# Attention of group two: half-row exponentials, transposes one pair behind the scores, sums and outputs on GpSimd

**Trace summary.** How to read it: one execution, slowest core, us unless ns; L and a number is a source line. 1 busy time by engine, 2 the same in 40 slices (tenths; PEclk the granted TensorE clock), 3 DMA queues, 4 the chain that set the end, 5 groups by cost and what they waited for, 6 DMA issues and landing times.

```text
span 3256.5 us, 41937 instructions
## 1 busy us (share of the span) xinstructions
PE 3153.2 (97%) x15075; PEld 2625.2 (81%) x15075; DVE 2020.3 (62%) x3449; ACT 1298.7 (40%) x2213; POOL 798.8 (25%) x680
## 2 busy tenths in 40 slices
PE   8997999999999999999999999999999999999998
PEld 7875788888888888888887878888888888788886
DVE  6987358688807537599995862769767688510001
ACT  4336421533237431361112854128666178421111
POOL 3432200165774100011313520000211334111312
PEclk9998999999999999999999999999999999999999
DMA  7973856599993656535554046553555510545554
GB/s 240 299 246 127 306 192 220 201 290 289 290 296 126 235 205 216 213 149 193 192 194 181 14 173 228 207 195 116 220 194 194 200 53 21 187 168 194 194 194 162
DMA packets 178529, 635.98 MB, mean 195 GB/s; under 512 B 11357, under 2 KB 96905, under 8 KB 116776
## 3 DMA queue, kind: packets, MB, share of 16 engines
q1 hardware_dynamic: 164016, 583.05, 51.6%
q10 hardware_dynamic: 14328, 50.42, 4.0%
HBM read 474.04 MB, written 159.38 MB: 195 GB/s over the span
## 4 chain that ended last, share of the span: by engine, by line
PE 81%; ACT 4%; issue 2%; DVE 2%; POOL 1%; DMA 1%; DVEq 0%; ACTq 0%; POOLq 0%; SPq 0%
PE PS L1906 19%; PE PS L1857 15%; PE PS L1859 15%; PE PS L1858 15%; PE PS L2087 3%; PE PS L1956 2%; PE PS L1880 2%; PE PS L1957 2%; PE PS L1881 1%; PE PS L1882 1%; PE PS L1867 1%; PE PS L2109 1%; PE PS L2110 1%; ACT probs L1057 1%; PE PS L2140 1%
## 5 line engine op out<-in xcount | busy, mean ns | idle before, releaser
L1906 PE MATMUL PS<-WS,HT 128*128 128x512 f32 x2088 | 482.8, 391 | 3.2 <-POOL WS L594 3.2
L1906 PEld LDWEIGHTS PS<-WS,HT 128*128 128x128 f32 x2088 | 393.9, 189 | 85.7 <-issue 3.6
L1857 PE MATMUL PS<-HF,WS 128*128 128x512 f32 x1008 | 392.3, 389 | 1.1 <-POOL WS L594 1.0
L1452 DVE TENSOR_SCALAR_CACHE_REDUCE flags<-W,cand 128x640 uint8<-128x640 f32 (+9 forms) x272 | 372.5, 1369 | 32.4 <-DVE cand L1487 24.5
L1859 PE MATMUL PS<-HF,WS 128*128 128x512 f32 x1008 | 392.2, 389 | 0.0
L1858 PE MATMUL PS<-HF,WS 128*128 128x512 f32 x1008 | 392.2, 389 | 0.0
L594 POOL TENSOR_TENSOR WS<-RAW,WS 128x1024 fp32r<-128x1024 f32 x116 | 279.1, 2406 | 362.6 <-ACT WS L804 349.8
L1857 PE MATMUL PS<-HT,WS 128*128 128x512 f32 x816 | 322.0, 395 | 0.5 <-DVE HT L1272 0.3
L1859 PE MATMUL PS<-HT,WS 128*128 128x512 f32 x816 | 318.4, 390 | 0.0
L1858 PE MATMUL PS<-HT,WS 128*128 128x512 f32 x816 | 318.2, 390 | 0.0
L732 POOL TENSOR_TENSOR TMP<-TMP 128x512 f32<-128x512 f32 x88 | 116.6, 1325 | 792.7 <-ACT TMP L1183 792.5
(11 more groups left out here) (301 smaller groups left out, 6424.4 us busy)
## 6 DMA issues: line engine op xcount, KB each, us to landing
WS<-split_weights_scratch SPq DMA_DIRECT2D x234, 1024.0 KB, 4.8
split_weights_scratch<-WS SPq DMA_DIRECT2D x116, 1024.0 KB, 5.0
W<-split_weights_scratch SPq DMA_DIRECT2D x114, 1024.0 KB, 4.8
RAW<-in_w_in SPq DMA_DIRECT2D x34, 512.0 KB, 6.1
RAW<-in_w_ffn_gate SPq DMA_DIRECT2D x22, 512.0 KB, 6.3
RAW<-in_w_ffn_up SPq DMA_DIRECT2D x22, 512.0 KB, 6.4
RAW<-in_w_ffn_down SPq DMA_DIRECT2D x22, 512.0 KB, 5.7
gate_b_scratch<-TMP ACTq DMA_DIRECT2D x32, 256.0 KB, 5.3
```

The lines of the kernel that those rows point to most:

```text
L1452: step(nc.vector.tensor_scalar(flags[:, 0:n], keys(g, t, 0, n), cand[:, t:t + 1].bitcast(f32), 0.0, op, ALU.add, accum_out=count[:, t:t + 1]))
L1857: mm(PS[:, bank, :], wh, src[:, 0, k, :], start=k == 0, stop=False)
L1906: ins = mm(PS[:, 2 * t + half, :], lhs, split(c, w_part)[:, half * 512:(half + 1) * 512], start=first and part == 0 and w_part == 0, stop= ...
```

**Timings so far.**

| | before |
|---|---|
| median of three runs | 3254.82 us (3254.49 to 3256.01) |
| profiled execution, its own time | 3258.29 us |
| span of its profile | 3256.5 us |
| PE busy | 3153.2 us (97%) |
| VectorE (DVE) busy | 2020.3 us (62%) |
| ScalarE (ACT) busy | 1298.7 us (40%) |
| GpSimd (POOL) busy | 798.8 us (25%) |
| L2087, transposes of probabilities | 174.7 us busy, 1088 of them |
| L1057, share of the chain that ended last | 1% |

**Computes.**

```python
def block(xs):                      # one block of 128 queries, 8 heads of 64, one shared k and v
    start, qb, qib, wb = xs
    ...
    _, idx = lax.top_k(score, topk)             # 256 keys per query
    k_sel = gather(k, idx)
    v_sel = gather(v, idx)
    att = jnp.einsum('bqhd,bqkd->bhqk', qb, k_sel).astype(jnp.float32) * (HEAD_DIM ** -0.5)
    dist = (t[None, :, None] - idx).astype(jnp.float32)
    att = att - slopes[None, :, None, None] * dist[:, None]
    valid = (idx <= t[None, :, None])[:, None]
    att = jnp.where(valid, att, -jnp.inf)
    p = jax.nn.softmax(att, axis=-1).astype(v.dtype)
    return jnp.einsum('bhqk,bqkd->bqhd', p, v_sel)
```

**Change tried.** Two conditions change. In group two each exponential becomes two over half rows, two pairs of probability rows are held instead of four, the transposes follow the scores by one pair instead of two, the two half sums are added and the reciprocals spread on GpSimd, and the outputs are added and weighed on GpSimd out of one ScalarE copy of the whole result, instead of being added on VectorE and weighed on GpSimd. The first group stays as it was: its `halved(0)` is false, so `ways(0)` is still (4, 2).

```diff
         def ways(g):
 
-            return (4, 2) if g < 2 else (2, 1)
+            return (2, 1) if halved(g) else (4, 2)
...
         def halved(g):
 
-            return g >= 2
+            return g >= 1
```

**Estimate beforehand.** ScalarE was taken to pace group two's attention: about 79 us of work becomes some 86, taking 98 to 100 us at 86 to 88 per cent busy. With 17 us more, it predicted 3272 us, between 3261 and 3283.

**Outcome.** The kernel now needs 0.78% more time.

The changed kernel takes 3281.03 us (median of four runs, 3280.28 to 3282.89) against 3255.41 us: a ratio of 1.0078, with an interval of 1.0066 to 1.009. It is 25.6 us slower, inside the stated range of 3261 to 3283 and near its upper end. The profiled execution took 3281.01 us, its span 3279.2 us against 3256.5 us before.

What follows compares the result with a forecast made beforehand.

Steps and rivals of the forecast that it cites:

- The stage lies on the critical path: Group two's attention, about 1004 to 1085 us: its 81 us grow or shrink straight into the kernel's end.
- ScalarE paces the stage before, and gets 6 to 7 us more work: Group two's attention: ScalarE, about 79 us of work, gains net 9 us of durations, perhaps 6 to 7 after overlap.
- The shorter lag takes away slack: Group two's attention: transposes follow their exponential by one round of scores, ScalarE's copy waits for them; 98 to 100 us.
- 86 to 88%: Group two's attention: assumed busy share of ScalarE, at which its 86 us of work take 98 to 100 us.
- one round of scores and a copy: Group two's attention: a pair's transposes follow its exponential by one round of scores; ScalarE's next copy waits for those transposes.
- The way to the other side: Group two: early transposes leave nothing waiting, the second drain round (about 5 us) goes; about 3251 us; faster 0.05.
- GpSimd late now and then: Group two's attention: GpSimd, with sums, outputs and rows of the block before, may sometimes be late; no separate size given.

**Why the forecast held, and which term was too small.**

**Main cause.** The transposes of a pair of heads now follow its scores by one pair instead of two. With that, TensorE has nothing to do between a pair's scores and its exponential, and ScalarE nothing to copy until TensorE has transposed. In the last block TensorE stood idle 1.17 us and ScalarE 1.24 us in a pair. Over the stage TensorE stood idle ahead of the transposes 17.7 us waiting for exponentials, in 14 waits, where before there was none. The kernel before with the shorter lag and nothing else took 3276.89 us, 19.6 us more than before. The changed kernel with the lag of two restored, and four pairs held, took 3262.76 us, only 5.5 us more. With four pairs held and everything else of the change in place, a lag of one against a lag of two costs 17.2 us (3279.91 against 3262.76), out of 25.6 in all.

**The stage lies on the critical path: right.** It grew from 85.5 to 108.4 us, 22.9 us, and the whole span by 22.7 us. The output projection behind it lost 1.6 us more, with TensorE's granted clock at its lower level for 3.4 us, which the forecast did not have; the stage had begun 2.3 us earlier in that execution.

**ScalarE paces the stage before, and gets 6 to 7 us more work: right, 5.6 us.** It was busy 19.56 of 20 us, with TensorE nearly as full at 19.54. ScalarE's busy time over the program rose 5.6 us. With the lag restored the rest of the change cost 5.5 us, but some 2.4 of these lie in one pair that took 7.38 us instead of 4.97, where TensorE waited for GpSimd. An exponential's 0.27 us and 0.857 ns a column (from 823 ns at 640 columns and 1152 ns at 1024) give 0.71 us for 512 columns, and 0.716 us was measured. The Trainium skill, ScalarE: Activation LUTs, Rules for kernel authors, budgets about 0.3 us an instruction and 0.83 ns an element; this trace agrees.

**The shorter lag takes away slack: right in kind, too small in size.** The prediction took the share of time in which ScalarE is busy from the first part of group three's attention, 16.15 of 20 us, and put 86 to 88% for group two, although it said itself that shorter rows cover less of the trip. Measured were 64.91 of 80 us, 81%, just group three's share. With the forecast's own 79 us of work plus the 5.6 measured, 81% gives 104 us for the stage, 23 more than 81. That share of 86 to 88%, with no row behind it, is the step that failed: it made the stage 98 to 100 us, and the forecast 17 us where 25.6 were measured.

**What composes the trip was not in the forecast.** It spoke of one round of scores and a copy. The trace shows, for the largest pairs, 5.0 us of unbroken TensorE work and then on ScalarE a second half row, a copy of transposed tiles and the first half row that the transposes need, 2.0 us: 7.11 us a pair against 5.86 us. That the second half row matters was shown by putting it behind the first half row of the second head, with no work added or removed: 3273.21 us against 3280.92 us run beside it, 7.7 us less, of which the profiles place 4.8 to 5.9 us in the stage.

**The way to the other side: did not come.** It supposed that half exponentials release the transposes early enough for nothing to wait. It also counted on a drain (the work behind the last scores) some 5 us shorter: from the last pair's exponential of the second head to the last output copy it was 14.7 us before and 12.7 us after, 2 us less, with part of it at the lower clock. As to the first point, the first half row of the second head is queued on ScalarE behind the second half row of the first head, so the half that should be early is not. The Trainium skill, Perfetto Trace Analysis, Optimizing Scalar/DVE Operations, says that where ScalarE is not saturated but leaves bubbles on others, breaking up instructions may let work end sooner. Here, at a lag of one, the kernel with whole rows and the old outputs took 3276.89 us and the changed one about 3281 us: the division and the work on GpSimd together gained nothing net in this order. The reordered kernel, at 3273.21 us, shows that the order cost the changed kernel more than that distance.

**GpSimd late now and then: right.** In the changed kernel it was late once: a pair took 7.52 us, against 6.42 and 6.46 us for the pairs on either side, and TensorE waited 0.8 us for the spreading of reciprocals. Moving the reciprocals and outputs there alone gave 3258.81 us, a ratio of 1.001 with an interval of 1.0 to 1.002. It takes 5.7 us of durations and 2.6 us of busy time off ScalarE and yields nothing that can be seen, since GpSimd starts a spreading of reciprocals behind masks and row work, and ScalarE then stands idle 2.74 us once.

**What stays open.** The 5.5 us of halves and outputs together aren't divided further: 1.6 us for the outputs and about 4 for the halves, by medians, are within a few us of each other's uncertainty, and the halves alone were not run. Nor was the number of pairs held shown to cost or give anything: four pairs held instead of two gave 3279.91 us, about 1 us from the changed kernel's 3281.03 and 3280.92. How much of the 25.6 us is TensorE's lower clock, and what brings it on, was not tested; the projection's 1.6 us is the only part that can be read off, and it stands in the profile of the kernel with the lag restored as well.

**What to carry to other kernels.**

A scheme that serves long rows need not serve short ones: a pipeline's lag has to cover the round trip from one engine to the next and back, and that trip has fixed parts, while the work that covers it shrinks with the row. Before shortening a lag, list what stands in each engine's program order between the input's arrival and the instruction that the other engine waits for, and add it up; busy shares of an engine that stands still part of the time tell less. If the lag must be short, put what the other engine waits for first: here that order alone gave 7.7 us, 4.8 to 5.9 of them in the stage itself.

**What the runs showed that was not expected.**

- With the reciprocals and outputs moved to GpSimd and nothing else changed, ScalarE had 5.7 us of durations less and there was no measurable gain, although it had been busy 19.56 of 20 us: TensorE was nearly as full, and GpSimd's program order put a 2.74 us stall in place of it.
- TensorE ran at its lower clock for some 3.4 us in the output projection of four profiled executions (the changed kernel twice, with four pairs held, and with the lag restored): the first projected result was copied 6.8 us after the last attention output. In the other four (the kernel before, the lag alone, the work on GpSimd alone, the reordered ScalarE) it was 5.2 us. The wait ahead of it, 2.3 us, was the same in the reordered kernel, so that wait alone does not decide it.
- An addition over 64 rows of 128 columns took 0.450 us on GpSimd (L653), and 0.281 us on VectorE before (L1679, with one input in PSUM), 1.6 times as long. The Trainium skill, GPSIMD Engine Reference, Elementwise — side-by-side cycle accounting, has 1.96 times for a much longer addition; this trace agrees in direction, and its smaller ratio is the one that counts here.
- Three kernels with a lag of one, with two or four pairs held, whole or half rows, had nearly the same wait for weight loads ahead of the transposes: 24.1, 24.4 and 24.0 us. Only the order on ScalarE (17.6) or the lag (4.5) changed it.
